# Another order of the layer-0 projections on the vector, scalar and tensor engines

**Profile.** One profiled execution on the slowest core, in us unless ns is written; L12 is line 12 of the kernel. 1 busy time (PEld: TensorE's weight loads), 2 busy tenths in 40 slices (PEclk: granted clock), 3 DMA queues, 4 the chain that ended last, 5 costly groups with the idle time before them and its releaser, 6 DMA issues.

```text
span 1449.6 us, 17894 instructions
## 1 busy us (share of the span) xinstructions
PE 1406.7 (97%) x6623; PEld 1155.5 (80%) x6623; DVE 1159.7 (80%) x1063; ACT 960.5 (66%) x841; POOL 9.1 (1%) x51
## 2 busy tenths in 40 slices
PE   7979999999989999999999999999999999999998
PEld 5757788887867888888888888878888888888886
DVE  6884554446686899998898899888889989888986
ACT  5584534344575777777777777767777777777774
POOL 2000000000000000000000000000000000000000
PEclk9999999999999999999999999999999999999999
DMA  8405655365504999999999999989999999999993
GB/s 279 159 30 204 222 183 180 119 232 174 174 8 154 332 380 367 355 377 375 334 353 377 364 358 377 376 297 379 371 366 355 376 358 325 377 377 344 376 369 117
DMA packets 181600, 421.52 MB, mean 291 GB/s; under 512 B 9241, under 2 KB 12365, under 8 KB 181517
## 3 DMA queue, kind: packets, MB, share of 16 engines
q1 hardware_dynamic: 178460, 418.56, 80.5%
q0 software_dynamic: 560, 1.59, 0.4%
q10 hardware_dynamic: 2496, 0.23, 0.1%
HBM read 419.28 MB, written 1.06 MB: 290 GB/s over the span
## 4 chain that ended last, share of the span: by engine, by line
PE 86%; DVE 8%; ACT 3%; issue 2%; DMA 1%; ACTq 0%; DVEq 0%; SPq 0%
PE ps L1753 27%; PE ps L1755 26%; PE ps L1754 26%; PE ps L2211 2%; DVE w_lo L1511 1%; DVE w_lo L1090 1%; DVE work L1199 1%; DVE h L1640 1%; PE ps L2177 1%; ACT w_hi L939 1%; PE ps L2189 0%; PE ps L2188 0%; DMA router<-in_od_router_dram 0%; DMA h<-in_x_dram 0%; ACT w_hi L673 0%
## 5 line engine op out<-in xcount | busy, mean ns | idle before, releaser
L1511 DVE TENSOR_TENSOR w_lo<-raw,w_hi 128x2048 fp32r<-128x2048 f32 x336 | 768.3, 2290 | 105.8 <-ACT w_hi L939 105.1
L939 ACT ACTIVATE w_hi<-raw 128x2048 fp32r<-128x2048 f32 x336 | 644.8, 1919 | 242.7 <-PE ps L1755 242.6
L1753 PE MATMUL ps<-w_hi,xT_hi 128*128 128x512 f32 (+2 forms) x1312 | 514.9, 392 | 10.5 <-DVE w_lo L1090 3.0
L1755 PE MATMUL ps<-w_hi,xT_lo 128*128 128x512 f32 (+2 forms) x1312 | 507.7, 387 | 0.0
L1754 PE MATMUL ps<-w_lo,xT_hi 128*128 128x512 f32 (+2 forms) x1312 | 507.4, 387 | 0.0
L1753 PEld LDWEIGHTS ps<-w_hi,xT_hi 128*128 128x128 f32 x1312 | 247.0, 188 | 64.2 <-issue 6.1
L1755 PEld LDWEIGHTS ps<-w_hi,xT_lo 128*128 128x128 f32 x1312 | 246.8, 188 | 50.6
L1754 PEld LDWEIGHTS ps<-w_lo,xT_hi 128*128 128x128 f32 x1312 | 247.1, 188 | 47.2
L1090 DVE TENSOR_TENSOR w_lo<-raw,w_hi 128x2048 fp32r<-128x2048 f32 (+4 forms) x65 | 138.3, 2137 | 102.4 <-ACT w_hi L673 102.3
L1753 PE MATMUL ps<-w_hi,hT_hi 128*128 128x512 f32 (+1 forms) x548 | 215.4, 393 | 2.0 <-DVE hT_lo L1104 2.0
L1754 PE MATMUL ps<-w_lo,hT_hi 128*128 128x512 f32 (+1 forms) x548 | 213.6, 390 | 0.0
(11 more groups left out here) (288 smaller groups left out, 646.6 us busy)
## 6 DMA issues: line engine op xcount, KB each, us to landing
raw<-in_od_ex_gate_dram SPq DMA_DIRECT2D x112, 1024.0 KB, 5.9
raw<-in_od_ex_up_dram SPq DMA_DIRECT2D x112, 1024.0 KB, 6.0
raw<-in_od_ex_down_dram SPq DMA_DIRECT2D x112, 1024.0 KB, 5.8
raw<-in_od_w_qkv_dram SPq DMA_DIRECT2D x12, 1024.0 KB, 5.4
raw<-in_ev_ff_gate_dram SPq DMA_DIRECT2D x10, 1024.0 KB, 5.4
raw<-in_ev_ff_up_dram SPq DMA_DIRECT2D x10, 1024.0 KB, 5.1
raw<-in_ev_ff_down_dram SPq DMA_DIRECT2D x10, 1024.0 KB, 5.0
raw<-in_ev_w_in_dram SPq DMA_DIRECT2D x5, 1024.0 KB, 9.1
```

The lines of the kernel that those rows point to most:

```text
L939: act.activation(w_hi[:, (DENSE + q) % SPLIT, :], raw[:, r, :], ACT.Copy).then_inc(hi_ready, 1)
L1511: dve.tensor_tensor(w_lo[:, k, :], raw[:, raw_of(DENSE + q), :], w_hi[:, k, :].bitcast(F32), ALU.subtract).then_inc(lo_ready, 1)
L1753: pe.matmul(out, x_hi, hi, start=start, stop=False)
L1755: return pe.matmul(out, x_lo, hi, start=False, stop=stop)
```

**Old kernel.**

| Quantity | Value |
|---|---:|
| Median of 3 runs | 1451.37 us |
| Lowest and highest run | 1448.97 and 1451.43 us |
| Profiled execution, span | 1449.6 us |
| PE busy | 1406.7 us, 97% |
| DVE busy | 1159.7 us, 80% |
| ACT busy | 960.5 us, 66% |
| Chain that ended last, PE's share | 86% |

**Reference program.**

```python
u = rmsnorm(h, ev_norm_mix[i]) @ ev_w_in[i]              # 256 x 1024 @ 1024 x 1952
ya = mla_attention(u[..., :o1], u[..., o1:o2], u[..., o2:o3], ...)   # 256, 128 and 32 columns
# inside mla_attention:
q = jnp.einsum('bsr,rhd->bhsd', rmsnorm(c_q, g_cq), w_uq)
kv = jnp.einsum('bsr,rhd->bhsd', rmsnorm(c_kv, g_ckv), w_ukv)
q_rot = apply_rope(rmsnorm(q[..., A_NOPE:], g_qn[A_NOPE:]), cos, sin)
k_rot = apply_rope(rmsnorm(k_rope, g_kn[A_NOPE:]), cos, sin)
```

**Change tried.** DVE makes the low part of unit 2 ahead of the angles, and ACT the high part of unit 3 ahead of the sine. The copies of chunk 0, the sums of squares, the scaling of the compressed rows and their low parts move ahead of small work on the lambdas, the router and the shared key; the parts of `uq` are made in between. PE turns the compressed rows between the two tiles of unit 3 instead of behind it. A new semaphore lets DVE copy `ukv` after its first tile. On ACT, the turned queries of token tile 0 go ahead of the copy of chunk 3, and the second root behind the turned queries.

```diff
# ScalarE
             split_to(SPLIT)
             load_rows()
+            split_to(SPLIT + 1)
             act.wait_ge(angles_ready, 1)
             act.activation(trig[:, :, :, :], turns[:, :, :, :], ACT.Sin).then_inc(trig_ready, 1)
-            project("in", 0, u0, EVEN_IN, [0])
+            copy_out(0, "in", u0, EVEN_IN, 0)
             ...
             act.activation(sq_c, u0[:, :, 0:O_BQ], ACT.Square).then_inc(u_squared, 1)
+            split_to(AT["uq", 0, 0] + 1)
             act.wait_ge(u_sums, 1)
             ...
             act.activation(sq_b, u0[:, :, O_BQ:O_BV], ACT.Square).then_inc(u_squared, 1)
-            act.wait_ge(u_sums, 2)
-            act.activation(rs[:, 48:80], ss[:, 48:80], ACT.Sqrt, ...).then_inc(u_roots, 1)
-            project("in", 0, u0, EVEN_IN, range(UP_AFTER + 1, IN_J))
             for t in range(TT):
                 for half in range(2):
                     turn_q(4 * t + 2 * half, ...)
+                if t == 0:
+                    project("in", 0, u0, EVEN_IN, range(UP_AFTER + 1, IN_J))
+            act.wait_ge(u_sums, 2)
+            act.activation(rs[:, 48:80], ss[:, 48:80], ACT.Sqrt, ...).then_inc(u_roots, 1)
# VectorE
             norm_reciprocals(0)
+            split_to(SPLIT)
             dve.wait_ge(pos_landed, 16)
             ...
             dve.tensor_scalar(turns[:, :, :, :], ...).then_inc(angles_ready, 1)
-            split_to(SPLIT)
+            copy_out("in", 0, u0, EVEN_IN, 0)
+            split_to(SPLIT + 1)
+            dve.wait_ge(u_squared, 1)
+            dve.tensor_reduce(ss[:, 0:2], sq_c[:, :, 0:O_CKV], AX.X, ALU.add)
+            ...
+            split_to(AT["uq", 0, 0] + 1)
+            dve.wait_ge(u_roots, 1)
+            link(dve.reciprocal(rs[:, 0:6], rs[:, 0:6]))
+            ...
+            turn_gains()
+            dve.wait_ge(gains_ready, 2)
+            for t in range(TT):
+                dve.wait_ge(c_psum, t + 1)
+                scale(4 + t, t, 3, G_C)
+            for t in range(TT):
+                low_part(4 + t, cT(hT_lo, t), cT(hT_hi, t), 3).then_inc(c_ready, 1)
             dve.wait_ge(rows_landed, 16 * n_rows)
             ...
-            project("in", 0, u0, EVEN_IN, [0])
-            ...
             project("in", 0, u0, EVEN_IN, range(1, UP_AFTER))
-            dve.wait_ge(unit_used, AT["ukv", 0, 0] + 1)
             dve.wait_ge(rel_stored, 16)
             for t in range(TT):
+                if t == 0:
+                    dve.wait_ge(kv_psum, 1)
+                else:
+                    dve.wait_ge(unit_used, AT["ukv", 0, 0] + 1)
                 for m in range(2):
                     dve.tensor_copy(kva[:, t, m * N:(m + 1) * N], ...).then_inc(up_vec, 1)
# TensorE, chunk 1 and ukv
+                            if layer == 0 and (j, u, t) == (UP_AFTER - 1, 1, 0):
+                                turn_compressed()
                         ins.then_inc(unit_used, 1)
-                        if layer == 0 and (j, u) == (UP_AFTER - 1, 1):
-                            turn_compressed()
             ...
-            ins.then_inc(unit_used, 1)
+                ins.then_inc(kv_psum if t == 0 else unit_used, 1)
```

More of the change, by code:

```diff
@@ L358, in trunk @@
         c_ready = sem("c_ready")
+        kv_psum = sem("kv_psum")
         up_act = sem("up_act")
@@ L717, in project, with copy_out @@
                                    scale=rstd[:, 4 * layer:4 * layer + 1]).then_inc(proj_act[layer], 1)
+            def copy_out(layer, kind, u, total, j):
+                a, m = cols(j, total)
+                if j == 0:
+                    act.wait_ge(rstd_ready, 2 * layer + 1)
+                act.wait_ge(unit_used, AT[kind, j, 1] + 1)
+                act.activation(u[:, 0, a:a + m], ps[:, 4 + 2 * (j % 2), 0:m], ACT.Copy,
+                               scale=rstd[:, 4 * layer:4 * layer + 1]).then_inc(proj_act[layer], 1)
             def scale_bias():
@@ L810, in _ @@
             act.activation(sq_b, u0[:, :, O_BQ:O_BV], ACT.Square).then_inc(u_squared, 1)
-            act.wait_ge(u_sums, 2)
-            act.activation(rs[:, 48:80], ss[:, 48:80], ACT.Sqrt, scale=1.0 / B_DH, bias=eps[:, 0:1]).then_inc(u_roots, 1)
-            project("in", 0, u0, EVEN_IN, range(UP_AFTER + 1, IN_J))
             for t in range(TT):
@@ L816, in _ @@
                     turn_q(4 * t + 2 * half, qta[0:A_QK, 4 * half:4 * half + 4, t * P:(t + 1) * P], A_QK, G_AQ)
+                if t == 0:
+                    project("in", 0, u0, EVEN_IN, range(UP_AFTER + 1, IN_J))
+            act.wait_ge(u_sums, 2)
+            act.activation(rs[:, 48:80], ss[:, 48:80], ACT.Sqrt, scale=1.0 / B_DH, bias=eps[:, 0:1]).then_inc(u_roots, 1)
             act.wait_ge(lam_sums, 1)
@@ L1265, in _ @@
             dve.tensor_scalar(turns[:, :, :, :], trig[:, :, :, :], PI_BELOW, -PI_BELOW, ALU.min, ALU.max).then_inc(angles_ready, 1)
-            split_to(SPLIT)
+            copy_out("in", 0, u0, EVEN_IN, 0)
+            split_to(SPLIT + 1)
+            dve.wait_ge(u_squared, 1)
+            dve.tensor_reduce(ss[:, 0:2], sq_c[:, :, 0:O_CKV], AX.X, ALU.add)
+            dve.tensor_reduce(ss[:, 2:4], sq_c[:, :, O_CKV:O_KR], AX.X, ALU.add)
+            dve.tensor_reduce(ss[:, 4:6], sq_c[:, :, O_KR:O_BQ], AX.X, ALU.add).then_inc(u_sums, 1)
+            split_to(AT["uq", 0, 0] + 1)
+            dve.wait_ge(u_roots, 1)
+            link(dve.reciprocal(rs[:, 0:6], rs[:, 0:6]))
+            for t in range(TT):
+                dve.tensor_scalar(u0[:, t, 0:O_CKV], u0[:, t, 0:O_CKV], rs[:, t:t + 1], None, ALU.mult)
+                dve.tensor_scalar(u0[:, t, O_CKV:O_KR], u0[:, t, O_CKV:O_KR], rs[:, 2 + t:3 + t], None, ALU.mult).then_inc(c_normed, 1)
+            turn_gains()
[3 more added lines that the diff above has]
+                scale(4 + t, t, 3, G_C)
+            for t in range(TT):
+                low_part(4 + t, cT(hT_lo, t), cT(hT_hi, t), 3).then_inc(c_ready, 1)
             dve.wait_ge(rows_landed, 16 * n_rows)
+            for t in range(TT):
+                dve.scalar_tensor_tensor(out=kr[:, t, :], in0=u0[:, t, O_KR:O_BQ], scalar=rs[:, 4 + t:5 + t],
+                                         in1=ga_rot[:, 1, :], op0=ALU.mult, op1=ALU.mult)
             for m in range(2):
@@ L1275, in _ @@
             ins.then_inc(lam_sums, 1)
-            turn_gains()
-            dve.wait_ge(gains_ready, 2)
             dve.wait_ge(router_zero, 1)
```

**Outcome.** New time over old: 0.9949, so faster.

The changed kernel takes 1443.91 us (median) against 1451.27 us before, timed together: 7.36 us less, ratio 0.9949 with a 95% interval of 0.9937 to 0.9962. Four of its five runs lie between 1443.29 and 1445.19 us; the fifth, at 2360.15 us, ran at a mean granted clock of 0.556 in place of 0.993 to 0.997 and is left out of the ratio.

A forecast was written before the change was run, and what follows sets the result against it. Tensor engine bounds the kernel, waiting on vector and scalar engines in the first 75 us. Waits 2.1 + 2.0 + 0.9 + 0.5 = 5.5 us, plus 1.0 us clock, sum to 6.5 us: 1444.9 us, range 1441.8 to 1448.2.

The forecast's parts named there:

- the early low part of unit 2: Ahead of the angles, the vector engine makes it almost free in idle time, removing the tensor engine's 2.1 us wait.
- The compressed rows turned inside unit 3: Behind chunk 1, the 2.0 us wait for their low part should hide behind the second tile of unit 3.
- The clock: From 40 to 50 us, granted 0.83; full clock would save about 1.7 us, counted 1.0 since the drop may move.
- The key copies: Copying the keys tile by tile should remove 0.9 us of the tensor engine's waits.
- the turned queries: Turning queries before the second root saves up to 0.9 us, counted 0.5 since the vector engine turns keys then.
- The lead reaches the end: Behind the first 75 us the tensor engine is nearly always busy, so a lead gained there should reach the end.
- The way to the other side: Late compressed rows stall unit 3 about 4 us, 1.2 GHz for 12 us costs over 4: near 1453 us; slower: 0.03.

**Why the prediction was right, and where its reasoning was wrong.**

The forecast was 1444.9 us, 6.5 us below the kernel before; measured were 1443.91, and 7.36 us less than before. The direction, the place and nearly the size were right. The account of how the change pays was wrong in its largest point.

**The main cause.** The projections begin earlier because the chain that prepares the compressed rows and the next units' low parts no longer runs behind small work that waits for the router's rows (32 KB, the last of the small loads) to land. Before, DVE waited until 27.62 us for these rows and then did 1.3 us of work on lambdas, gains and router before unit 3's low part, chunk 0's copy and the compressed rows. After, that work comes at 35.8 us, when nothing waits for it. With only the work on lambdas, gains and router put back in its old place the kernel took 1451.41 us, ratio 0.9997 (0.9984 to 1.001) to the kernel before: in the median all 7.36 us were lost. Not all of this is the place in the order: the rows landed after 8.8 us there, against 5.6 in the kernel before, and PE's new wait of 5.1 us would be about 1.9 us with the earlier landing (an estimate from these numbers; not run). The forecast has no term for this move, and PE's waits, from which it was added up, don't name it. The chain of waits does: it runs from the router's DMA through DVE to the start of `uq`. The move is necessary and not the whole: the other steps below pay on top of it. What it gives alone on the kernel before was not run, nor was ACT's earlier high part of unit 3.

**The step that doesn't hold: the early low part of unit 2 was said to fit "almost free" and stood as 2.1 us in a plain sum of PE's waits, whatever else was changed.** Made alone on the kernel before, it cost 5.1 us (1456.09 against 1450.98, ratio 1.0041). An earlier low part also frees a raw buffer, so the next 1 MB weight load started at 22.67 us in place of 26.49, and the router's rows, issued at 22.0 us, took 8.7 us to land in place of 5.6. With that load held until the rows had landed, the kernel took 1451.59 against 1451.22, ratio 1.0002: no loss, and no gain either, since PE then waited for unit 3 and for the compressed rows. Only in the changed kernel, where the other path is shorter, does the step count: taken back there, it moved `uq` by 1.74 us and the median by 1.3 (the intervals overlap, so the size rests on the trace).

The changed kernel has the same late landing, 8.3 us, and doesn't suffer by it, because nothing urgent waits for the rows any more. The Trainium skill's page "DMA: Bandwidth & Descriptors", section "Issuing engines are not separate DMA queues", says that DMAs started by different engines end on the same 16 engines and interleave; the traces agree: the router's rows, issued from ACT's queue, land in 5.5 to 6.0 us in the three kernels where SyncE's load starts at 26.1 us or later, and in 6.6 to 11.2 us in the five where it starts at 22.6 to 22.7 us.

**The compressed rows turned inside unit 3, 2.0 us: right.** With the turn put back behind unit 3, `uq` started 2.19 us later and the kernel took 1446.78 us, 2.9 us more than the changed kernel.

**The clock, counted at 1.0 us of 1.7: too little.** From `uq` to chunk 2 the kernel before needed 9.64 us and the changed one 6.92; less the 0.88 us wait for the key copies, 1.84 us are the clock's. The forecast took off part because the drop might only move; in the changed kernel's profiled execution it didn't, the clock stands at 1.00 from 20 to 70 us. With the turn put back behind unit 3, the granted clock fell to 0.50, which is 1.2 GHz, from 40 to 42 us, behind the 2.1 us wait that ended at 38.3 us. But with unit 2 early and the load held, a wait of 1.9 us at the same place was followed by no drop, so the 1.84 us are what these executions show, and what decides on a drop stays open.

**The key copies, 0.9 us: right; the turned queries, 0.5 us: near in size, but by another wait.** Put back together they took 1.79 us at the first scores (1.02 by chunk 2, 0.77 behind it); the median rose by 2.2 us, with overlapping intervals. The forecast took its 0.5 us from the 0.9 us that PE waits for the turned queries ahead of the first scores. That wait still lasts 0.9 us in the changed kernel; gone is a wait of 0.5 us between the two halves of PE's turns of the queries and keys. That the size came out is luck.

**The lead reaches the end: right.** It was 7.75 us at the first scores, 7.20 at the output projection, 7.5 us at the end of the profiled executions.

**The way to the other side** was a stall inside unit 3 with a low clock behind it. The changed kernel has none. With the small work put back it came in another form, 5.1 us ahead of unit 3 with the clock at 0.70 from 30 to 40 us, and ended level with the kernel before, not above it.

So the sum came out near because the whole change shortens both paths together. The lead grows by 2.12 us to unit 2, 2.15 to `uq`, 2.72 to chunk 2 and 0.76 to the first scores, against terms of 2.1, 2.0, 0.9 + 1.0 and 0.5 us. It is not that each wait is worth its size alone: unit 2's 2.1 us were worth minus 5.1 alone, nothing with the load held, and 1.7 us at `uq` in the changed kernel. That the change also moved the small work, without which the sum fails, the forecast didn't reckon with; there it was lucky.

**What to carry to other kernels.**

A wait on the busiest engine is a price only if no other path ends at the same point; read the chain of waits back from there, and look for a landing or small work that stands in order before something urgent. When a producer runs earlier, ask which buffer it frees and which transfer starts then: that transfer may delay a small load that another engine is waiting for. Put work on late-landing small data behind the work that feeds the bottleneck. The Trainium skill's page "Perfetto Trace Analysis", section "Optimization Strategies" under "Optimizing DMA Performance", advises to work on the engines that block the critical path when the matmul engine idles; the traces here agree, with the addition that the longest of the waits that this change removes, the one for unit 2, did not name that path.

**What the runs showed of the hardware.**

A small load took longer to land where a 1 MB load started right behind it. The router's rows (32 KB) were issued at 21.9 to 22.1 us in all eight kernels, and each landing is that of one profiled execution:

| Load of unit 6 issued, us | Kernel | Router's rows, us to landing |
|---:|---|---:|
| 28.04 | unit 2 early, load held | 6.0 |
| 26.49 | before | 5.6 |
| 26.13 | changed, unit 2 back | 5.5 |
| 22.74 | changed | 8.3 |
| 22.70 | changed, turn behind unit 3 | 11.2 |
| 22.67 | unit 2 early | 8.7 |
| 22.64 | changed, keys and turned queries back | 6.6 |
| 22.58 | changed, small work back | 8.8 |

With the load at 22.6 to 22.7 us the landings spread from 6.6 to 11.2 us, so the load's start is not all that decides. That the early load makes the difference in time was tested once, by holding it: 1456.09 us fell to 1451.59.

The low clock did not follow every such wait. It fell to 0.50 behind a wait of 2.0 us in the kernel before and of 2.1 us with the turn put back, but stayed at 1.00 from 30 to 50 us in the profiled execution with the load held, where PE waited 1.6 us and then 1.9 us. What decides it was not tested. Nor does the clock column show every such stretch: in chunk 0's first unit the matmuls start 0.43 us apart until 14.3 us in the kernel before and until 14.8 us in the changed one, against 0.23 us behind that, yet the column reads 1.00 from 10 to 20 us in the kernel before and 0.83 in the changed one. This stretch is about the same in both and adds nothing to the lead.
